# Staging a sample's queries on GpSimd and ScalarE instead of VectorE, in a decoder step with two kinds of attention

### What does this kernel compute?

```python
def mla_sample(q_abs, q_rope, c_kv, k_rope, lat_past, kr_past):
    s_past = (einsum('bqhc,bkc->bhqk', q_abs, lat_past)
              + einsum('bqhr,bkr->bhqk', q_rope, kr_past)) * MLA_SCALE
    s_new = (einsum('bqhc,bkc->bhqk', q_abs, c_kv)
             + einsum('bqhr,bkr->bhqk', q_rope, k_rope)) * MLA_SCALE
    ...
def fox_sample(q, k, v, logf, k_past, v_past, logf_past):
    s_past = einsum('bqhd,bkhd->bhqk', q, k_past) * FOX_SCALE
    s_past = s_past + cum_new[..., :, None] + suffix[..., None, :]
    s_new = einsum('bqhd,bkhd->bhqk', q, k) * FOX_SCALE
    s_new = s_new + cum_new[..., :, None] - cum_new[..., None, :]
    ...  # causal mask, softmax over past and new, weighted sum of values
```

### What was edited?

The multiply that builds `qmat` and four of the small copies go to GpSimd. For sample b+1 they stand in the value phase of sample b, between the gathers n = 12 and n = 13, once the FoX probabilities have been transposed. The two halves of `qd` and the forget row go to ScalarE, at the head of the sample. VectorE does none of it.

```diff
@@ GpSimd
+            pool.wait_ge(sem("q_blocks"), 4)
+            def stage_blocks(s):
+                mask = split(C["qmask"], b=8).unsqueeze(3).broadcast_to([P, 16, 8, NS])
+                rows_s = split(qT, b=32)[:, :, s * NS:s * NS + NS].unsqueeze(2).broadcast_to([P, 16, 8, NS])
+                pool.tensor_tensor(qmat.rearrange("p b (e s) -> p b e s", s=NS), rows_s, mask, ALU.mult).then_inc(sem("qmat"), 1)
+            def stage_rest(s):
+                pool.tensor_copy(split(qa_b, b=NS), qabsT[:, :, s * NS + SEQ:s * NS + SEQ + NS]).then_inc(sem("q_staged"), 1)
+                pool.tensor_copy(split(qr_b, b=NS), qrT4s[:, :, s * NS:s * NS + NS]).then_inc(sem("q_staged"), 1)
+                pool.tensor_copy(krn_b[0:R, :], krTs[0:R, s * NS:s * NS + NS]).then_inc(sem("q_staged"), 1)
+                pool.tensor_copy(ncum_b[0:H, :], ncumN[0:H, s * NS:s * NS + NS]).then_inc(sem("q_staged"), 1)
+            stage_blocks(0)
...
                     if b or n >= 4:
                         keys(b, n)
+                    if b == 0 and n == 4:
+                        stage_rest(0)
+                    if n == 12 and b + 1 < NB:
+                        pool.wait_ge(sem(f"t_ready{U.bank(('pf', 1))}"), U.before(("pf", 1), b) + 1)
+                        stage_blocks(b + 1)
+                        stage_rest(b + 1)
@@ ScalarE
                 act.activation(fqk_h[:, :, FD:2 * FD], zf[:, 0:PT, bass.ds(b * FD + FW, FD)], ACT.Copy).then_inc(sem("p_staged"), 1)
+                act.activation(fkTa[64:64 + H, :], ncumT[64:64 + H, :], ACT.Copy, scale=ident[64:64 + H, 64 + b:65 + b]).then_inc(sem("fk_cum"), 1)
...
                 act.activation(cv[:, :, :], split(tb[:, 0:PT * VH], b=VH), ACT.Copy).then_inc(*took("cv"))
+                diag = split(qd, b=40)
+                act.wait_ge(sem("sn_ps"), b)
+                act.activation(diag[0:64, :, 0:4], fqTs[0:64, :, b * NS:b * NS + NS], ACT.Copy, scale=FOX_SCALE).then_inc(sem("q_staged"), 1)
+                act.activation(diag[64:128, :, 4:8], fqTs[64:128, :, b * NS:b * NS + NS], ACT.Copy, scale=FOX_SCALE).then_inc(sem("q_staged"), 1)
@@ VectorE
-                dve.wait_ge(sem("mla_scored"), 4 * b)
                 dve.wait_ge(sem("fox_scored"), NC * b)
-                dve.wait_ge(sem("q_blocks"), 4)
-                mask = split(C["qmask"], b=8).unsqueeze(3).broadcast_to([P, 16, 8, NS])
-                rows_b = split(qT, b=32)[:, :, bass.ds(b * NS, NS)].unsqueeze(2).broadcast_to([P, 16, 8, NS])
-                tt(qmat.rearrange("p b (e s) -> p b e s", s=NS), rows_b, mask, ALU.mult).then_inc(sem("qmat"), 1)
-                dve.wait_ge(sem("sn_ps"), b)
-                diag = split(qd, b=40)
-                ts(diag[0:64, :, 0:4], fqTs[0:64, :, bass.ds(b * NS, NS)], FOX_SCALE, None, ALU.mult).then_inc(sem("q_staged"), 1)
-                ts(diag[64:128, :, 4:8], fqTs[64:128, :, bass.ds(b * NS, NS)], FOX_SCALE, None, ALU.mult).then_inc(sem("q_staged"), 1)
-                cp(split(qa_b, b=NS), qabsT[:, :, bass.ds(b * NS + SEQ, NS)]).then_inc(sem("q_staged"), 1)
-                cp(split(qr_b, b=NS), qrT4s[:, :, bass.ds(b * NS, NS)]).then_inc(sem("q_staged"), 1)
-                cp(krn_b[0:R, :], krTs[0:R, bass.ds(b * NS, NS)]).then_inc(sem("q_staged"), 1)
-                cp(ncum_b[0:H, :], ncumN[0:H, bass.ds(b * NS, NS)]).then_inc(sem("q_staged"), 1)
-
-                dve.wait_ge(sem("p_scored"), 8 * b)
-                tt(fkTa[64:64 + H, :], ncumT[64:64 + H, :], ident[64:64 + H, bass.ds(b + 64, 1)].broadcast_to([H, SEQ]), ALU.mult).then_inc(sem("fk_cum"), 1)
```

### What does the profiler show before the change?

One profiled execution on the slowest core, in us unless ns is written; L12 is line 12 of the kernel. 1 busy time (PEld: TensorE's weight loads), 2 busy tenths in 40 slices (PEclk: granted clock), 3 DMA queues, 4 the chain that ended last, 5 costly groups with the idle time before them and its releaser, 6 DMA issues. The chain is left out here.

```text
span 1288.1 us, 29391 instructions
## 1 busy us (share of the span) xinstructions
PE 1110.3 (86%) x12769; PEld 769.0 (60%) x12769; DVE 553.9 (43%) x1205; ACT 258.8 (20%) x618; POOL 245.2 (19%) x296
## 2 busy tenths in 40 slices
PE   2899998898978888998888889997699999999980
PEld 0444445666565656666575666455588888777750
DVE  1321046638465554748465564334322222222227
ACT  2120003222312222121312222223011111111112
POOL 3000011223141322324141321000112121111110
PEclk9999988796989789697979779997599999999995
DMA  9854543768485867849585877801699999999915
GB/s 331 321 216 170 162 151 133 276 244 322 163 331 197 316 259 266 344 160 366 181 340 200 309 277 265 271 1 69 215 328 346 317 333 327 324 327 331 332 41 206
DMA packets 129774, 324.23 MB, mean 252 GB/s; under 512 B 21221, under 2 KB 88741, under 8 KB 109058
## 3 DMA queue, kind: packets, MB, share of 16 engines
q0 software_dynamic: 28416, 165.18, 34.3%
q1 hardware_dynamic: 93346, 127.77, 29.6%
q10 hardware_dynamic: 7904, 29.73, 6.3%
HBM read 319.24 MB, written 19.65 MB: 263 GB/s over the span
## 5 line engine op out<-in xcount | busy, mean ns | idle before, releaser
L939 PE MATMUL ps<-region 128*32 128x128 f32 (+9 forms) x11572 | 955.7, 369 | 114.6 <-DVE region L1865 38.2
L939 PEld LDWEIGHTS ps<-region 128*32 128x32 f32 (+2 forms) x11572 | 639.6, 129 | 395.6 <-issue 275.0
L942 PE MATMUL ps<-region 128*128 128x128 f32 (+6 forms) x1197 | 188.6, 288 | 29.5 <-ACT region L654 12.1
L942 PEld LDWEIGHTS ps<-region 128*128 128x128 f32 (+6 forms) x1197 | 138.9, 149 | 88.0 <-issue 73.3
L1865 DVE STREAM_TRANSPOSE region<-region 128x1024 f32<-128x1024 f32 x124 | 146.5, 1221 | 6.5 <-DVE region L1921 5.2
L532 POOL DMA_INDIRECT region<-in_cache_fox_v_dram,region x64 | 59.9, 937 | 285.2 <-PE ps L939 197.1
L532 POOL DMA_INDIRECT region<-in_cache_fox_k_dram,region x64 | 60.2, 941 | 250.0 <-PEq L1008 135.7
L2168 DVE COPY region<-ps 128x768 f32<-128x768 f32 x32 | 30.6, 957 | 169.8 <-PE ps L942 169.8
L595 POOL DMA_INDIRECT y_rows<-region x32 | 29.9, 936 | 248.3 <-ACT region L896 185.9
L770 ACT ACTIVATE region<-ps,region 128x128 f32<-128x128 f32 (+3 forms) x64 | 33.7, 527 | 215.0 <-DVE region L1903 139.6
L2177 DVE COPY region<-ps 32x256 f32<-32x256 f32 x96 | 41.0, 427 | 65.4 <-PE ps L939 64.6
(11 more groups left out here) (260 smaller groups left out, 532.8 us busy)
## 6 DMA issues: line engine op xcount, KB each, us to landing
region<-in_w_gate_dram SPq DMA_DIRECT2D x32, 1024.0 KB, 10.8
region<-in_w_up_dram SPq DMA_DIRECT2D x32, 1024.0 KB, 15.8
region<-in_w_down_dram ACTq DMA_DIRECT2D x28, 1024.0 KB, 12.5
region<-in_w_ada_dram SPq DMA_DIRECT2D x12, 2048.0 KB, 13.7
region<-in_w_in_dram SPq DMA_DIRECT2D x3, 2048.0 KB, 8.0
region<-in_x_prompt_dram SPq DMA_DIRECT2D x2, 2048.0 KB, 11.0
region<-in_w_o_dram SPq DMA_DIRECT2D x4, 1024.0 KB, 7.4
region<-in_w_down_dram SPq DMA_DIRECT2D x4, 1024.0 KB, 12.5
```

The source lines that it names most:

```text
L939: return pe.matmul(out, l, r, start=start, stop=stop, skip_group_check=True)
L942: return pe.transpose(out, in_, ident[0:in_.shape[0], 0:in_.shape[0]])
```

### How fast was the old version?

| | |
|---|---|
| median of three runs | 1291.57 us |
| profiled execution, its time / its span | 1290.05 us / 1288.1 us |
| PE busy | 1110.3 us (86%) |
| DVE busy | 553.9 us (43%) |
| ACT busy | 258.8 us (20%) |
| POOL busy | 245.2 us (19%) |
| key transposes on DVE (L1865), 124 of them | 146.5 us, 1221 ns each |
| idle of PE before L939, most of it after L1865 | 114.6 us, 38.2 us of it |
| DMA | 324.23 MB, mean 252 GB/s |
| mean granted clock of TensorE | 0.898 of full speed |

### What happened to the run time?

Change in run time: -1.3%.

The changed kernel takes 1273.49 us (median of four runs, 1271.4 to 1278.6), the kernel before 1291.86 us beside it. The ratio is 0.9874, with a 95% interval from 0.9843 to 0.9905: 16.3 us faster, with 12.3 to 20.3 us as the interval (the two medians alone differ by 18.4 us, which lies in it). The profiled execution took 1273.69 us, its span is 1271.8 us, and the mean granted clock 0.909 (0.898 before).

The account below looks back on a forecast made before the run. No engine was taken as the limit throughout; TensorE's waits at sample boundaries, behind VectorE's staging, mattered. Seven boundaries at 1.80 to 2.15 us give 12.6 to 15 us; 13.5 us was carried, predicting 1278 us, range 1269 to 1287.

Parts of the forecast that it names:

- Each boundary gives at least 1.80 us, TensorE's idle time, up to 2.15 us where VectorE sets the pace: 12.6 to 15 us: At the seven inner sample boundaries, taking 2.15 us of staging off VectorE gains 12.6 to 15 us in all.
- TensorE waits for key transposes 35.4 us in six samples, 5.9 us a sample: In the scoring, these TensorE waits were read as showing that VectorE also paces it later on.
- Sample 0 gives nothing: At the loop's first sample no gain was expected, as its keys are transposed ahead.
- The rest moves forward with the loop: The last phase starts after the loop and moves forward with it, so the full 13.5 us was carried.
- ScalarE has room: In the sample loop, ScalarE's added operations were expected to fall where it idles.
- GpSimd's multiply takes 1.5 us and stays hidden: Between two value gathers: multiply about 1.5 us, 2.3 us with four copies; next tile used 12 us later, lands in about 8.
- The way to a slower kernel that I named: GpSimd's multiply takes 6 us, gathers land late, TensorE waits 21 us over seven value phases: 1299 us; chance of slower 0.06.
- The clock is worth a few us either way: After the boundary TensorE's clock is 0.50 of full speed; less idling may shift its recovery, a few us either way.

### Why was the prediction right?

The main cause: VectorE paces the head of every sample's scoring, and in the kernel before 2.15 us of staging stood there ahead of its first key transposes. Without them the stretch from a sample's output scaling to the next one's first causal add fell from 9.68 to 7.48 us at the last boundary, and from 68.0 to 51.8 us over the seven boundaries inside the loop (9.50 to 9.68 us at six of them and 10.34 at one before, 7.34 to 7.49 us after, whatever the clock). These 16.2 us are most of the 18.9 us by which the seven samples behind them got shorter in the profiled pair. With all the staging left on VectorE, but done in the 5 to 6 us that it idles late in the value phase, the stretch was as short (7.49 us at the last boundary) and the kernel as fast as the times can tell (ratio to before 0.9872, from 0.9826 to 0.9918; the change has 0.9874). So it is the place in VectorE's order that costs, and neither its load nor the other engines' help.

The forecast was 1278 us (1269 to 1287), the time 1273.49; 13.5 us were forecast, 16.3 measured, with an interval of 12.3 to 20.3. Point by point:

- *Each boundary gives at least 1.80 us, TensorE's idle time, up to 2.15 us where VectorE sets the pace: 12.6 to 15 us.* The mechanism was right, and the upper end holds or is passed a little: from output scaling to causal add the last boundary gave 2.20 us, the mean of the seven is 2.3, and at nearly the same clock (0.63 and 0.65) the whole scoring half gave 2.21 us. The 1.80 us was the wrong term to take a low end from, for two reasons. It is the smallest wait of the seven: they were 1.80 to 2.88 us, 15.2 us in all. And TensorE's wait is what was left of VectorE's delay after TensorE's own small work, while VectorE, without idle time from its last copy to the causal add, carried the full delay on. The waits ahead of the first chunks fell by 11.6 us, the stretch by 16.2. With the forget row alone put back ahead of the transposes (0.68 us) the scoring half grew by 0.84 us at the same clock, and TensorE's wait from none to 0.88 us.
- *TensorE waits for key transposes 35.4 us in six samples, 5.9 us a sample.* This was misread: the stretch, 290 to 800 us, holds seven samples, so it is 5.1 us a sample; the 3.7 us of waits for value gathers are those of seven samples too. The sum of the forecast does not use either.
- *Sample 0 gives nothing.* Right: its first causal add and its output scaling came no earlier against the end of the preparation. The preparation took 2.4 us longer in the profiled run of the changed kernel, so the spans' difference of 16.3 us is 18.9 us in the seven later samples less 2.65 us at the start; that it equals the 16.3 us of the ratio is chance. The change is not the reason for the late start: with the forget row put back, or the multiply made four times, sample 0 was staged ahead in the same way, and its output scaling came at 285.47 and 286.04 us, against 287.15 before and 289.80 here.
- *The rest moves forward with the loop.* Right: 489.25 and 489.23 us from the last output scaling to the end. That they agree so closely is luck in part, since the same phase took 491.1 to 494.8 us in four other profiled runs in which nothing in it was altered.
- *ScalarE has room.* Right: the forget row took 0.72 us there, and ScalarE then idled 10.66 us before its next operation; the two scaled halves of the queries took 0.21 us each at the head of the sample, with 2.40 us of idle time behind them.
- *GpSimd's multiply takes 1.5 us and stays hidden.* It took 1.08 us, the whole staging 1.79 us between two gathers, where 2.3 us were forecast. TensorE's waits for value gathers were 1.9 us, after 3.7 before, so it is hidden. But I gave the next gather some 4 us to spare (used 12 us later, landing in 8) and looked at its tile alone. With the multiply made four times, 3.4 us more between the gathers, those waits rose to 10.1 us and 11.8 us of the gain were lost. The tile waited for was that of the last gather of the three behind the staging: it started as late as ever, but took 8.5 us to its use when the two before it had been pushed close to it. The way to a slower kernel that I named was real in kind; its condition, a multiply of 6 us, was not met.
- *The clock is worth a few us either way.* This stays open. In the profiled runs before and after the change the mean clock of the seven scoring halves was 0.71 and 0.77. Within the changed kernel a half took 32.50 us at 0.89 and 34.34 us at 0.65. Yet behind the first causal add the seven scoring halves took 183.0 us before and 183.2 us after, so the higher clock shows no gain there; what the seven samples gained beyond 16.2 us lies in the value halves (2.9 us), 1.8 us of it less waiting for value gathers. Over all runs the mean clock was 0.892 before (24 runs) and 0.912 after (four), and the kernel before was itself slower in runs at a lower clock (1287.7 us at 0.897, 1298.8 us at 0.888), so a share of the measured 16.3 us may go with the clock. Products of no use, put into TensorE's idle time at the boundary of the kernel before, raised the mean clock from 0.892 to 0.903 and moved the time by a ratio of 0.9988 (0.9964 to 1.0012).

The Trainium skill, page "GPSIMD Engine Reference", section "Elementwise — side-by-side cycle accounting", has a two-input operation on 2048 elements 1.96 times slower on GpSimd than on VectorE. The trace agrees in kind, with a smaller ratio at fewer elements: here the multiply of 512 elements took 1.08 us against 0.68 us, 1.6 times.

The Trainium skill, page "Perfetto Trace Analysis", section "Identifying the Most-Contended Engine", advises to optimize the engine with the highest occupancy first (for TensorE it judges the headroom by the work done or by the weight loads' share, 60% here), and its section "Optimization Strategy" to look, within a regime, for what blocks that engine. The trace agrees with the two taken together: TensorE was the busiest, 86% of the span, its wait at the boundary was ended by VectorE, busy 43%, and the gain lay in VectorE's order at one place.

### What carries over to other kernels?

When a busy engine waits for a less busy one, look at what the latter does just ahead of the operation that is waited for, and whether it idles somewhere earlier with the same inputs at hand: moving the work there gave the whole gain, as far as the times can tell, without another engine. Price such a move by the delay in the pacing engine's chain (2.15 us a boundary here), not by the waiting engine's idle time at one place (1.80 us), which can understate it where the pacing engine has no idle time of its own; and read that wait at more than one boundary. Before giving work to the engine that starts the gathers, count the time to spare of every gather behind it, not of the next alone.

### What did the runs show of the hardware that was not expected?

VectorE took longer over one copy while GpSimd worked. This copy of 1x128 elements, in the value half, took 0.47 us before and 1.62 us in the changed kernel, where GpSimd's query multiply (690.06 to 691.14 us) ran beside it: it started at 689.60 and ended at 691.22 us. It was so in all samples but the last, which has no multiply beside it (0.48 us), and with all the staging on VectorE the copy took 0.48 us throughout. It cost nothing here, since VectorE had 1.37 us of idle time behind the copy, of which 0.23 us were left. By what means GpSimd's multiply delays the copy no run shows.

TensorE's granted clock fell to half, from 2.4 to 1.2 GHz, within some 13 us after the output scaling at every one of the seven boundaries, before the change and after it, and stayed there for some 3 to 27 us. Where it fell and when it came back differed between samples of one run that did the same work: the seven scoring halves of the changed kernel had mean clocks from 0.65 to 0.89. The half's time moved far less than the clock did, by 34.34 - 32.50 = 1.84 us, which fits with VectorE pacing much of it.

The four small copies on GpSimd took 0.18 to 0.22 us each, against 0.15 to 0.18 us on VectorE.
